# Norm weights of the expert rows multiplied once on GpSimd instead of per expert on VectorE

## The diff under test

GpSimd loads the norm's weights as a row into every partition (`gain_row`). After the rows' unscaled copy went to HBM and the gather of expert 0 has read them, it multiplies both tiles of `xn` by that row, and only then deals them out. For experts 1 to 7 ScalarE copies the transposed rows straight from PSUM to `xh` and VectorE subtracts from PSUM; the multiply by VectorE stays for expert 0 and for the second loop.

```diff
--- before.py
+++ after.py
@@ -269,6 +269,7 @@
         share_of = wk(LATE + 384, TT, 2 * EXPERTS + 1)
         xg = wk(LATE + 512, KD, P)
         row_work = wk(LATE + 420, 84)
+        gain_row = wk(LATE + 512 + KD * P, D)
         psig = wk(3584, 4, 512)
         eh, el = gh[:, 0:KF // 2, :], gl[:, 0:KF // 2, :]
         eh, el = (x.rearrange("p c (a t) -> p (c a) t", a=2) for x in (eh, el))
@@ -396,6 +397,7 @@
         share_ready, chosen_slots = sem("share_ready"), sem("chosen_slots")
         pool_step, zeroed_rows, x_scattered, x_rows = sem("pool_step"), sem("zeroed_rows"), sem("x_scattered"), sem("x_rows")
         y_stored, y_rows, y_added, xn_back = sem("y_stored"), sem("y_rows"), sem("y_added"), sem("xn_back")
+        gain_loaded, scaled_rows = sem("gain_loaded"), sem("scaled_rows")
         last_yg, last_share, last_rows = sem("last_yg"), sem("last_share"), sem("last_rows")
         e_hi, e_xg, e_xgh, e_xgl = sem("e_hi"), sem("e_xg"), sem("e_xgh"), sem("e_xgl")
         tail_loaded = [sem(f"tail_loaded_{i}") for i in range(4)]
@@ -1227,6 +1229,9 @@
             pool.dma_start(y_slots[(EXPERTS - 1) * P:EXPERTS * P, :], zero_rows(P)).then_inc(zeroed_rows, 16)
 
             G = nc.gpsimd
+            pool.wait_ge(*xn_ready.after(6, TT - 1))
+            gains = a["vector_rows"][VROWS["ffn_g"][0] + KD:VROWS["ffn_g"][0] + 2 * KD, :]
+            pool.dma_start(gain_row, bass.AP(tensor=gains.tensor, offset=gains.offset, ap=[[0, P], [1, D]])).then_inc(gain_loaded, 16)
             slots8 = slot_of[:, :, 0:EXPERTS]
             wide_slot = row_work[:, 0:16].rearrange("p (t e) -> p t e", t=TT)
             product = row_work[:, 16:32].rearrange("p (t e) -> p t e", t=TT)
@@ -1257,6 +1262,11 @@
             then(G.tensor_scalar(moved_y, moved_y, no_row, None, ALU.add))
             then(G.tensor_copy(y_from[:, :], moved_y))
             pool.dma_start(xn_rows.rearrange("(t p) d -> p t d", p=P), xn[:, :, :]).then_inc(x_scattered, 16)
+            pool.wait_ge(gain_loaded, 16)
+            pool.wait_ge(x_scattered, 16)
+            pool.wait_ge(e_filled[X], 1)
+            for tt in range(TT):
+                then(G.tensor_tensor(xn[:, tt, :], xn[:, tt, :], gain_row, ALU.mult))
             pool.wait_ge(zeroed_rows, 32)
             for k in range(4):
                 G.indirect_dma_start(x_slots, bass.IndirectOffsetOnAxis(ap=x_to[:, k:k + 1], axis=0), xn[:, k % 2, :], None)\
@@ -1544,6 +1554,9 @@
                 act.wait_ge(e_xg, i + 1)
                 fn(xh, xg, ACT.Copy).then_inc(e_xgh, 1)
 
+            def turned_hi(o):
+                fn(xh, o[:, :].rearrange("p (c t) -> p c t", t=P), ACT.Copy).then_inc(e_xgh, 1)
+
             def expert(it, odd):
                 i = it * 2 + odd
                 over = odd >= EXPERTS
@@ -1573,9 +1586,12 @@
                     if n > 1 and (n % 2 or n == NF - 1):
                         turned_h((n - 2) // 2, c)
                 turned_h(NP, 4 * NF + 3)
-                if over or i < EXPERTS - 1:
+                if over:
                     e_result("gather", 0, 4 * NF + 7)
-                    gathered_hi(i + 1)
+                    gathered_hi(it * 2 + (odd - EXPERTS + 2))
+                elif i < EXPERTS - 1:
+                    o, _ = e_result("gather", 0, 4 * NF + 7)
+                    turned_hi(o)
                 for n in range(2):
                     o, free = e_result("y", n, UE)
                     if n == 0 and not over and i:
@@ -1591,7 +1607,8 @@
             act.wait_ge(flag_ready, 1)
             over = act.value_load(flag[0:1, 0:1], min_val=0, max_val=1)
             with act.If(over == 1):
-                gathered_hi(EXPERTS)
+                act.wait_ge(e_xg, 2)
+                fn(xh, xg, ACT.Copy).then_inc(e_xgh, 1)
                 with act.Fori(0, EXPERTS // 2) as it:
                     for odd in range(2):
                         expert(it, odd + EXPERTS)
@@ -2076,11 +2093,11 @@
                     last = V.tensor_scalar(pick[:, tt, :], iota, slot_of[:, tt, bass.ds(i, 1)], None, ALU.is_equal)
                 last.then_inc(e_pick, 1)
 
-            def gathered(i):
+            def gathered(n):
 
                 V.tensor_tensor(xg, wide[0][:, :].rearrange("p (c t) -> p c t", t=P),
                                 cols("ffn_g", KD, KD)[:, :, None].broadcast_to([P, KD, P]), ALU.mult).then_inc(e_xg, 1)
-                dve.wait_ge(e_xg, i + 1)
+                dve.wait_ge(e_xg, n)
 
             def gathered_lo(i):
 
@@ -2092,7 +2109,7 @@
                 rest_of_unit(s % HALF, (NU + pos) % RAW, hi_ready, it * (4 * UE) + 2 * s, lo_ready)
 
             dve.wait_ge(e_filled[X], 1)
-            gathered(0)
+            gathered(1)
             dve.sem_inc(e_drained[X], 1)
             gathered_lo(0)
 
@@ -2154,12 +2171,18 @@
                     o, free = e_result("up", n, c)
                     V.tensor_tensor(hm[:, n % 2, :], sA[:, n % 2, :], o[:, :], ALU.mult).then_inc(free, 1)
                 turned_h(NP, 4 * NF + 3)
-                if not last_one:
+                if over:
                     o, free = e_result("gather", 0, 4 * NF + 7)
-                    gathered(i + 1)
+                    gathered(it * 2 + (odd - EXPERTS + 3))
                     dve.sem_inc(free, 1)
                     keep_up(4 * NF + 8)
                     gathered_lo(i + 1)
+                elif not last_one:
+                    o, free = e_result("gather", 0, 4 * NF + 7)
+                    dve.wait_ge(e_xgh, i + 2)
+                    V.tensor_tensor(xl, o[:, :].rearrange("p (c t) -> p c t", t=P), xh.bitcast(F32), ALU.subtract).then_inc(e_xgl, 1)
+                    dve.wait_ge(e_xgl, i + 2)
+                    dve.sem_inc(free, 1)
                 keep_up(UE)
 
             for i in range(EXPERTS):
@@ -2172,7 +2195,7 @@
             with dve.If(over == 1):
                 pick_tokens(EXPERTS)
                 dve.wait_ge(e_filled[X], e_done(False, X) + 1)
-                gathered(EXPERTS)
+                gathered(2)
                 dve.sem_inc(e_drained[X], 1)
                 gathered_lo(EXPERTS)
                 with dve.Fori(0, EXPERTS // 2) as it:
```

## What the kernel has to compute

```python
def rmsnorm(x, g):
    xf = x.astype(jnp.float32)
    y = xf * lax.rsqrt(jnp.mean(xf * xf, axis=-1, keepdims=True) + EPS)
    return (y * g.astype(jnp.float32)).astype(x.dtype)

f = rmsnorm(h, ffn_norm_g[i])
...
logits = (xt @ router_w).astype(jnp.float32)
top_vals, top_idx = lax.top_k(logits, TOP_K)
gates = jax.nn.softmax(top_vals, axis=-1)
...
for e in range(N_EXPERTS):
    out = out + combine[:, e:e + 1] * swiglu(xt, w1[e], w3[e], w2[e])
```

## Where the time went without the edit

| | |
|---|---|
| time, median of 3 runs | 2061.86 us (2056.5 to 2062.35) |
| the profiled execution's own time | 2064.87 us |
| its span in the trace | 2063.1 us |
| TensorE (PE) busy | 1915.0 us, 93% |
| VectorE (DVE) busy | 1521.9 us, 74% |
| ScalarE (ACT) busy | 1241.1 us, 60% |
| GpSimd (POOL) busy | 34.6 us, 2% |
| mean granted clock of TensorE | 0.975 of full speed |

### Its profile

How to read it: one execution, slowest core, us unless ns; L and a number is a source line. 1 busy time by engine, 2 the same in 40 slices (tenths; PEclk the granted TensorE clock), 3 DMA queues, 4 the chain that set the end, 5 groups by cost and what they waited for, 6 DMA issues and landing times.

```text
span 2063.1 us, 23549 instructions
## 1 busy us (share of the span) xinstructions
PE 1915.0 (93%) x9301; PEld 1571.1 (76%) x9301; DVE 1521.9 (74%) x1670; ACT 1241.1 (60%) x1467; POOL 34.6 (2%) x59
## 2 busy tenths in 40 slices
PE   3889899989999999899799999999999999999997
PEld 2676799868778887687587877778778787887775
DVE  6774788556655544566588888888889888898985
ACT  2352555446554444465377777777777777776764
POOL 1000000000000000000200000000000000000100
PEclk8999999999999999899799999999999999999999
DMA  9563765574355555252499999999999999999992
GB/s 354 203 247 140 238 211 185 189 205 157 115 171 184 185 183 183 86 180 102 147 368 351 375 369 349 367 344 391 374 353 377 345 387 343 381 369 362 371 346 104
DMA packets 198568, 551.42 MB, mean 267 GB/s; under 512 B 8706, under 2 KB 44546, under 8 KB 198320
## 3 DMA queue, kind: packets, MB, share of 16 engines
q1 hardware_dynamic: 193568, 532.58, 71.1%
q0 software_dynamic: 4208, 15.99, 2.4%
q10 hardware_dynamic: 672, 1.25, 0.2%
HBM read 541.90 MB, written 12.08 MB: 269 GB/s over the span
## 4 chain that ended last, share of the span: by engine, by line
PE 62%; DVE 18%; DMA 10%; ACT 7%; issue 3%; SPq 0%; ACTq 0%; DVEq 0%
PE main L518 56%; DVE wlo L1662 10%; DMA raw<-in_moe_w 8%; ACT whi L1306 3%; PE X L518 2%; PE Y L518 2%; DMA raw<-in_w_in 1%; DVE work L1685 1%; PE Y L1023 1%; DVE gl L2121 1%; DMA raw<-in_ada_w 1%; ACT xn L1337 1%; DVE al L1653 1%; ACT gh L1564 0%; ACT work L1572 0%
## 5 line engine op out<-in xcount | busy, mean ns | idle before, releaser
L1662 DVE TENSOR_TENSOR wlo<-raw,whi 128x1024 fp32r<-128x1024 f32 x946 | 1108.7, 1221 | 277.6 <-ACT whi L1306 274.6
L1306 ACT ACTIVATE whi<-raw 128x1024 fp32r<-128x1024 f32 x946 | 946.3, 1053 | 496.7 <-PE main L518 274.0
L518 PE MATMUL main<-whi,al 128*128 128x512 f32 x1504 | 600.9, 400 | 40.5 <-DVE wlo L1662 13.8
L518 PE MATMUL main<-wlo,ah 128*128 128x512 f32 x1504 | 592.3, 394 | 0.0
L518 PE MATMUL main<-whi,ah 128*128 128x512 f32 x1504 | 592.2, 394 | 0.0
L518 PEld LDWEIGHTS main<-whi,al 128*128 128x128 f32 x1504 | 286.6, 191 | 114.4 <-issue 33.8
L518 PEld LDWEIGHTS main<-whi,ah 128*128 128x128 f32 x1504 | 286.2, 190 | 61.3
L518 PEld LDWEIGHTS main<-wlo,ah 128*128 128x128 f32 x1504 | 286.9, 191 | 57.4
L518 PE MATMUL main<-whi,gl 128*128 128x512 f32 x560 | 224.0, 400 | 11.5 <-DVE wlo L1662 11.5
L518 PE MATMUL main<-whi,gh 128*128 128x512 f32 x560 | 221.0, 395 | 0.0
L518 PE MATMUL main<-wlo,gh 128*128 128x512 f32 x560 | 221.0, 395 | 0.0
(11 more groups left out here) (264 smaller groups left out, 1256.1 us busy)
## 6 DMA issues: line engine op xcount, KB each, us to landing
raw<-in_moe_w SPq DMA_DIRECT2D x338, 1024.0 KB, 7.2
raw<-in_dense_w SPq DMA_DIRECT2D x42, 1024.0 KB, 5.0
raw<-in_w_in SPq DMA_DIRECT2D x40, 1024.0 KB, 5.2
raw<-in_ada_w SPq DMA_DIRECT2D x24, 1024.0 KB, 7.0
raw<-in_w_up SPq DMA_DIRECT2D x22, 1024.0 KB, 5.2
raw<-in_w_down SPq DMA_DIRECT2D x11, 1024.0 KB, 5.0
raw<-in_w_o SPq DMA_DIRECT2D x8, 1024.0 KB, 5.1
raw<-in_ple_gate_w SPq DMA_DIRECT2D x8, 1024.0 KB, 5.1
```

The source lines that it names most:

```text
L518: ins = nc.tensor.matmul(out, lhsT, rhs, start=start, stop=stop)
L1306: fn(whi[:, s, half], raw[:, r, half], ACT.Copy).then_inc(sem, 1)
L1662: last = V.tensor_tensor(wlo[:, s, half], raw[:, r, half], whi[:, s, half].bitcast(F32), ALU.subtract)
```

## A guess before measuring

The prediction took TensorE and the weight stream together to hold the kernel in the expert stage. It counted 1 us for each of seven changeovers: 2061.9 - 7 = 2055 us, range 2047 to 2062.

## Timing with the edit

Change in run time: -0.66%.

The changed kernel takes 2048.03 us (median of 4 runs, 2043.47 to 2049.55) against 2060.5 us before (4 runs, the earlier three among them): 12.5 us less, ratio 0.9934 with a 95% interval of 0.9915 to 0.9954, so between 9.5 and 17.5 us. The profiled execution took 2047.3 us, with a span of 2045.5 us in the trace.

What follows compares the result with a forecast made beforehand.

Steps and rivals of the forecast that it cites:

- a chain which ends in a stall of TensorE: Between two experts: ScalarE waits 2.67 us for VectorE's multiply, VectorE 2.13 us for the next half weight, TensorE idles 1.10 us.
- the time of the new order: At a changeover: ScalarE copies rows at about 1619.3 us, next weight's high half ready by about 1622.4, low half near 1624.3.
- The size of the stall: TensorE between two experts: 1.10 us idle, 1.4 us with the small stall that follows; seven changeovers give at most 10 us.
- the discount for the weight stream: Expert stage, stream at 0.98: part of the gain returns as waits for weights, so 1 us for each of seven changeovers.
- The changeover ahead of expert 0: The first changeover, ahead of expert 0, adds a microsecond or two of gain.
- The price of GpSimd's work: Before the scatter: two GpSimd multiplies of 128x1024 and a row load are taken by some 60 us of slack.
- the way to the other side: Stream gives whole gain back, GpSimd slows VectorE's splits in expert 0, scatter collides with weights: some 2064 us; slower 0.08.

## Review

### Why the prediction missed: the stall was worth more, and no return to the weight stream showed

The kernel became faster because TensorE no longer stands still between two experts. Before, VectorE multiplied the next expert's rows by the norm's weights, ScalarE waited 2.67 us for the product before its copy, VectorE then waited 2.13 us for ScalarE's next split, and TensorE lost 2.0 us seven times, 14.3 us in all, counted from the starts of its matmuls. After the change it loses 0.1 us in all. About 2.3 us are lost anew in expert 0, where GpSimd now multiplies, and the rest, 11.9 us, is the measured 12.5 within its interval (9.5 to 17.5). With the old chain put back, and GpSimd's scaling kept, the time was 2062.47 us against 2061.13 us of the kernel before: all of the gain lies in the chain.

Point by point:

- That the multiply, the copy and the next split form a chain which ends in a stall of TensorE was right, and so was the time of the new order. The prediction put the low half of the next weight 2 us earlier; counted from the start of VectorE's split ahead of the rows, its split starts 2.0 us earlier (3.65 us after that start instead of 5.63).
- The size of the stall was too small. The prediction took 1.4 us from the idle times of the profile, which begin at modelled ends of matmuls. The starts, 0.23 us apart when nothing is missing, show 2.0 us lost.
- The step that failed most is the discount for the weight stream ("I don't count all of that"): since the weight stream kept the DMA engines busy for a share of 0.98, the prediction let part of the gain return as waits for weights, and counted 1 us instead of 1.4 for each of seven changeovers, 7 us. No such return shows in the times. A return of that share would have left about 10.1 of the 14.2 us that TensorE no longer loses at the changeovers; less the 2.3 us of expert 0 that is 7.8 us, below the measured interval of 9.5 to 17.5. With the multiply alone put back, or the wait alone, the kernel took 2052.24 and 2052.5 us, 8.9 and 8.6 us less than before; the losses at their changeovers (4.6 and 5.3 us in all), with those of expert 0, give 7.7 and 6.7 us less. ScalarE's waits for weights can't decide it: they fell from 119.8 to 107.9 us in the expert stage, but with the old chain put back they were 99.3. A share of 0.98 said that some transfer was under way nearly always; it did not say that the stream could give no more. Over six experts it moved 365 GB/s before and 375 after, and 412 in 10 us of the changed kernel.
- The changeover ahead of expert 0 was to add a microsecond or two of gain, which the sum then left out. It could not add any: that multiply stays on VectorE, and TensorE's wait ahead of expert 0 is 3.66 us in both traces.
- The price of GpSimd's work was put at nothing, since the rows are wanted late. It is about 2.3 us in the traces. All four kernels with GpSimd's scaling lose 4.7 to 5.0 us in expert 0 by the starts, both kernels without it 2.6 to 2.7. The times alone don't show it: with the old chain put back and GpSimd's scaling kept, the kernel was 1.3 us slower than before, with an interval from 0.2 us less to 3.9 more. The forecast had this cost only as the way to the other side. The deadline of the rows was kept, but a split on VectorE took 3.19 us instead of 1.22 beside GpSimd's multiply, and the dealing-out came 10 us later. Behind it ScalarE waited 2.72 us for a weight, and TensorE 1.76 us for that weight's low half. That the transfers of the rows slowed that weight is likely, as its own transfer took 10.4 us where the median is 7.2, but it isn't shown: behind the slow split the next transfer was also issued later, at 1030.24 us instead of 1028.47. How the 2.3 us divide between the two was not tried.

The Trainium skill, in "SBUF — State Buffer", section "Who interferes with whom", says that a VectorE instruction with two SBUF inputs contends with a GpSimd instruction that reads SBUF, over a port pair that works as an exclusive lock. The trace agrees: VectorE's slow split began at 1025.88 us, GpSimd's second multiply ended at 1027.99, and the split ended at 1029.07, 1.08 us behind it and close to its usual 1.22 us. GpSimd's first multiply, which began while VectorE was splitting, took 3.42 us, and the second 2.41.

So of the forecast of 2055 us the chain of waits held, and two terms erred in the same direction: the stall was taken at 1.4 us where 2.0 were lost, and 0.4 us of it were given back to the weight stream, which did not take them. The unpriced 2.3 us of expert 0 hid some of that, by luck.

### What to carry to other kernels

A stall that recurs at the same place, with the same length, in every iteration was worth about its length by the starts of the matmuls, times its count, for stalls of up to 2.0 us here; with stalls of 3.3 us and more it stayed open. A busy share near 1 of the transfer queue is no reason by itself to discount it, if the bytes per second can still rise. An operation that one engine waits for between two of another engine's steps can cost more than its own time: the multiply of 1.22 us cost 0.65 us where nobody waited for it, the wait without it 0.7, and the whole chain 2.0. Moving work to an idle GpSimd isn't free for that time: look at what VectorE reads meanwhile, and at which transfers the moved DMA now meets.

### What the runs showed of the hardware that was not expected

A stall of 1.10 us left TensorE's granted clock at 1.00 in the kernel before (window 1626.0 to 1629.0 us). With VectorE's multiply of the next rows done twice the stall was 2.36 us in the changeover shown, and in five of seven changeovers the clock was lower for some time after it: 0.67 in the mean over 3.1 us in that one, with starts as much as 0.43 us apart instead of 0.23, which is the lower of its two levels, 1.2 GHz. Where it fell, a changeover lost between 4.1 and 4.5 us; in the two where it stayed at 1.00, 3.24 and 3.27. A subtract of 128x1024 fp32 elements from PSUM took VectorE 1.22 us, as long as one from SBUF, and ScalarE copied as many from PSUM in 1.01 us and from SBUF in 1.06 us: reading the rows straight from PSUM cost neither engine anything.
